# A linear-attention stage prepares its next head pair inside the last wave of the pair ahead, with fewer VectorE passes

## The diff under test

Preparation is split. `pre` (decay gate, rate gate, scans, squared key and the Ln of its norm) runs for the first pair ahead of everything, and for the other three inside the phase `(2,None)` of the pair ahead. `main` is what is left between the pairs. Three sums are taken differently: the squared and the scaled key are made by ScalarE (Square and Copy with a scale per partition) and not by VectorE; the bounds on norm and variance go into the bias of ScalarE's Ln, which reads PSUM itself, so two VectorE passes that copied PSUM go; and a matrix `centre` (identity minus 1/64 within a head) gives the centred output in PSUM in one product, whose square ScalarE reads there. The staged copies of weights, parameters and values by GpSimd go. The gate product now waits until VectorE has read the centred output, since it takes its banks.

```diff
-            between(0, None)
+            pre(0)
+            main(0, None)
             for m in range(PAIRS):
-                waves(m)
-                between(m + 1 if m + 1 < PAIRS else None, m)
+                for back, front in PHASES:
+                    phase(m, back, front)
+                main(m + 1 if m + 1 < PAIRS else None, m)
...
# ScalarE: pre is key_squares, decay_gate, rate_gate, norm_log; in phase(m, back, front):
+                if front is None and m + 1 < PAIRS:
+                    key_squares(m + 1)
+                    decay_gate(m + 1)
                 if back is not None:
                     act.wait_ge(sm["mh_done"], qb + 1)
...
                 if front is None:
+                    if m + 1 < PAIRS:
+                        rate_gate(m + 1)
+                        norm_log(m + 1)
                     store_y()
...
# TensorE: main, and phase(m, back, front)
+                    spread(centre[:, :], slice(0, P), at_rt[:, 1, 0:W1], 3).then_inc(sm["mean_done"], 1)
...
+                    pe.wait_ge(sm["yc_ready"], f + 1)
+                    spread(head_ones[:, :], slice(0, P), y_var, 0).then_inc(sm["var_done"], 1)
                 if p is not None:
                     pe.wait_ge(sm["rk_ready"], p + 1)
+                    pe.wait_ge(sm["log_ready"], 2 * p + 1)
+                    spread(head_ones[:, :], slice(0, P), kh, 0).then_inc(sm["bonus_done"], 1)
+                if f is not None:
+                    pe.wait_ge(sm["ymid_ready"], f + 1)
+                    spread(g2[:, f * P:(f + 1) * P], slice(0, P), pb[:, 13, 1:PBW], 3).then_inc(sm["zg_done"], 1)
...
                     solved(back, qb, 1)
+                if front is None and m + 1 < PAIRS:
+                    decay_low(m + 1)
...
                     transfer(back, qb)
+                if front is None and m + 1 < PAIRS:
+                    rate_low(m + 1)
...
                         state(m, back, c)
+                        if c == 1 and m + 1 < PAIRS:
+                            key_norm(m + 1)
...
# VectorE: main(p, f), and phase(m, back, front)
+                    dve.wait_ge(sm["exp_ready"], 3 * p + 3)
+                    chain.wait(k_step)
+                    k_step = chain.step(dve.tensor_tensor(T1, T7, T3, ALU.mult))
+                    chain.wait(k_step)
+                    dve.scalar_tensor_tensor(T7, query_tile(p), rw_par[:, p, 4:5], T7, ALU.mult, ALU.mult)\
+                       .then_inc(sm["rk_ready"], 1)
+                    chain.wait(b_step)
+                    chain.step(dve.tensor_tensor(T6, T5, T4, ALU.mult))
                     chain.step(dve.scalar_tensor_tensor(T0, T5, -1.0, T0, ALU.mult, ALU.mult))
...
+                    chain.step(dve.tensor_tensor(T2, T2, query_tile(p), ALU.mult))
+                if f is not None:
+                    dve.wait_ge(sm["vroot_ready"], f + 1)
+                    dve.tensor_tensor(thirds(y_mid), PS[:, 3:6, 0:G3], thirds(y_var), ALU.mult)\
+                       .then_inc(sm["ymid_ready"], 1)
+                    dve.wait_ge(sm["ymid_ready"], f + 1)
+                    y_step = chain.step(dve.scalar_tensor_tensor(y_mid[:, :], y_mid[:, :], rw_par[:, f, 5:6], key_tile(f),
+                                                                 ALU.mult, ALU.add))
...
+                    chain(dve.tensor_tensor(thirds(key_tile(p)), PS[:, 0:3, 0:G3], thirds(value_tile(p)), ALU.mult))
                 if f is not None:
                     dve.wait_ge(sm["zg_done"], f + 1)
+                    chain.wait(y_step)
+                    dve.scalar_tensor_tensor(thirds(query_tile(f)), thirds(y_mid), rw_par[:, f, 6:7], PS[:, 3:6, 0:G3],
+                                             ALU.add, ALU.mult).then_inc(sm["gated"], 1)
...
                         new_state(c)
+                        if m + 1 < PAIRS:
+                            scan(m + 1, 3 * c, 3)
```

More of the change, by code:

```diff
@@ L802, in phase @@
                         store_y()
[L804 to L807, removed]
+            act.wait_ge(sm["rw_loaded"], 48)
+            act.wait_ge(sm["gated"], 1)
+            over_pairs(pre, main, phase)
         def rwkv_pool(pool):
@@ L811, in rwkv_pool @@
             pool.wait_ge(sm["gated"], 1)
[L813 to L828, removed]
+            for m in range(PAIRS):
                 for w in range(3):
@@ L851, in between, with pre, main @@
+            def pre(p):
+                decay_low(p)
+                rate_low(p)
+                key_norm(p)
+            def main(p, f):
                 if f is not None:
                     pe.wait_ge(sm["y_stored"], 3 * f + 4)
[L853 removed]
                     pe.wait_ge(sm["s_new"], 17 * f + 17)
[L855 to L857 removed]
@@ L1081, in phase @@
                         outside(m, back)
-            over_pairs(between, waves)
+            over_pairs(pre, main, phase)
         def rwkv_dve(dve, chain):
-            for t in (at_rt[:, :, W1:WP], kt_[:, W1:WP], bt_[:, W1:WP], bonus[:, W1:WP], v_cur[:, W1:WP],
+            for t in (at_rt[:, :, W1:WP], kt_[:, W1:WP], bt_[:, W1:WP], kh[:, W1:WP],
                       decay_end[:, :]):
@@ new lines, in rwkv_dve, with scan @@
+            T0, T2, T1 = at_rt[:, 0, 0:W1], at_rt[:, 1, 0:W1], kt_[:, 0:W1]
+            T3, T4, T5, T6, T7 = pinv[:, 0:W1], bonus[:, 0:W1], kk_[:, 0:W1], bt_[:, 0:W1], kh[:, 0:W1]
+            NC = SEQ // CHUNK + 1
+            scanned = {}
+            def scan(p, first, count):
+                if first == 0:
+                    dve.wait_ge(sm["sg_ready"], 2 * p + 1)
+                for c in range(first, min(first + count, NC)):
+                    c0 = c * CHUNK if c < SEQ // CHUNK else W1 - DEC
+                    scanned[p] = chain.step(dve.tensor_tensor_scan(kt_[:, c0:c0 + CHUNK], ones[:, 0:CHUNK],
+                                                                   at_rt[:, 0, c0:c0 + CHUNK], 0.0, ALU.mult, ALU.add))
@@ L1150, in between @@
-                if f is not None:
-                    chain.wait(end)
-                    end = chain.step(dve.tensor_tensor(y_mid[:, :], y_mid[:, :], tile(f + 4), ALU.add))
-                if p is not None:
-                    k_step = chain.step(dve.tensor_scalar(T1, T4, rc[:, 3:4], rc[:, 7:8], ALU.mult, ALU.add))
-                    chain.wait(b_step)
-                    chain.step(dve.tensor_tensor(T6, T6, T3, ALU.mult))
-                    chain.wait(k_step)
-                    k_step = chain.step(dve.tensor_tensor(T1, T1, tile(p), ALU.mult))
@@ L1160, in between @@
[L1160 to L1168 removed]
+                    dve.wait_ge(sm["affine_ready"], p + 1)
@@ L1289, in phase @@
                         hats(front + 1)
-            def waves(m):
-                hats(0)
-                for back, front in PHASES:
-                    phase(m, back, front)
-            over_pairs(between, waves)
+            over_pairs(pre, main, phase)
         STEPS = PAIRS * BLOCKS
```

203 lines of the change are left out of this document (98 added, 105 removed).

## What the kernel has to compute

```python
w = -jax.nn.softplus(-(w0 + jnp.tanh(wd) @ w2)) - 0.5
a = jax.nn.sigmoid(a0 + ad @ a2);  g = jax.nn.sigmoid(gd) @ g2
kk = heads(k * kk_scale)
kk = kk / jnp.maximum(jnp.sqrt(jnp.sum(kk * kk, axis=-1, keepdims=True)), 1e-12)
kh = heads(k * (1 + (a - 1) * k_a))
decay = jnp.exp(-jnp.exp(heads(w)))
y, wkv = rwkv7_scan(rh, decay, kh, vh, -kk, kk * ah, wkv0)
mean = jnp.mean(y, axis=-1, keepdims=True)
var = jnp.mean(jnp.square(y - mean), axis=-1, keepdims=True)
y = (y - mean) * lax.rsqrt(var + LNX_EPS) * lnx_w + lnx_b
y = y + jnp.sum(rh * kh * r_k, axis=-1, keepdims=True) * vh
out = y.reshape(b, t, C_B) * g
```

## Where the time went without the edit

| | us |
|---|---|
| median of three runs | 3162.52 (3159.8 to 3165.54) |
| the profiled execution | 3155.14 |
| its span, first to last instruction | 3153.3 |
| busy in the span: TensorE, VectorE, GpSimd, ScalarE | 2839.7, 1259.7, 822.7, 741.2 |

### One profiled run, no edit

How to read it: one execution, slowest core, us unless ns; L and a number is a source line. 1 busy time by engine, 2 the same in 40 slices (tenths; PEclk the granted TensorE clock), 3 DMA queues, 4 the chain that set the end, 5 groups by cost and what they waited for, 6 DMA issues and landing times.

```text
span 3153.3 us, 58855 instructions
## 1 busy us (share of the span) xinstructions
PE 2839.7 (90%) x24335; PEld 2696.8 (86%) x24335; DVE 1259.7 (40%) x2432; ACT 741.2 (24%) x1359; POOL 822.7 (26%) x595
## 2 busy tenths in 40 slices
PE   5997658558898999999999999899889999999996
PEld 4996547447588999999999999767889999999996
DVE  5126656655643221211112489985332221121122
ACT  2001232332533212112122320054332111121211
POOL 3121000000034323223233622200343232232245
PEclk9998779889899999999999999999999999999998
DMA  5693000000020111111111211110211111111112
GB/s 124 67 61 50 2 2 4 2 2 4 20 91 34 37 57 40 40 51 40 50 41 40 104 47 47 50 56 1 91 33 40 54 45 42 47 42 45 47 39 72
DMA packets 54004, 138.69 MB, mean 44 GB/s; under 512 B 7248, under 2 KB 23248, under 8 KB 53584
## 3 DMA queue, kind: packets, MB, share of 16 engines
q1 hardware_dynamic: 53840, 136.31, 17.3%
HBM read 119.71 MB, written 16.59 MB: 43 GB/s over the span
## 4 chain that ended last, share of the span: by engine, by line
PE 85%; DVE 9%; ACT 2%; issue 2%; DMA 1%; SPq 0%; ACTq 0%; DVEq 0%; POOL 0%; POOLq 0%
PE PS L321 23%; PE PS L323 23%; PE PS L322 23%; PE PS L1405 2%; PE PS L845 2%; PE PS L1356 2%; PE PS L939 1%; PE PS L1431 1%; DVE zc L1583 1%; PE PS L951 1%; PE PS L891 1%; DVE xx L1280 1%; DVE c_s L1506 1%; PE PS L903 1%; PE PS L954 1%
## 5 line engine op out<-in xcount | busy, mean ns | idle before, releaser
L321 PE MATMUL PS<-h_hi,w_hi 128*128 128x384 f32 (+1 forms) x3456 | 1134.8, 328 | 63.8 <-POOL w_lo L413 26.3
L322 PE MATMUL PS<-h_lo,w_hi 128*128 128x384 f32 (+1 forms) x3456 | 1132.5, 328 | 0.0
L323 PE MATMUL PS<-h_hi,w_lo 128*128 128x384 f32 (+1 forms) x3456 | 1132.1, 328 | 0.0
L413 POOL TENSOR_TENSOR w_lo<-w_raw,w_hi 128x1024 fp32r<-128x1024 f32 (+2 forms) x208 | 469.4, 2257 | 1113.7 <-ACT w_hi L391 1113.7
L321 PEld LDWEIGHTS PS<-h_hi,w_hi 128*128 128x128 f32 x3456 | 652.3, 189 | 65.0 <-issue 64.7
L322 PEld LDWEIGHTS PS<-h_lo,w_hi 128*128 128x128 f32 x3456 | 652.5, 189 | 0.3
L323 PEld LDWEIGHTS PS<-h_hi,w_lo 128*128 128x128 f32 x3456 | 652.3, 189 | 0.0
L391 ACT ACTIVATE w_hi<-w_raw 128x1024 fp32r<-128x1024 f32 (+2 forms) x208 | 201.8, 971 | 915.8 <-PE PS L323 879.3
L683 DVE TENSOR_TENSOR x<-PS,x 128x384 f32 (+1 forms) x240 | 128.4, 536 | 556.4 <-PE PS L323 546.8
L323 PE MATMUL PS<-hid_hi,w_lo 128*128 128x384 f32 (+1 forms) x1056 | 346.9, 328 | 0.0
L321 PE MATMUL PS<-hid_hi,w_hi 128*128 128x384 f32 (+1 forms) x1056 | 346.7, 328 | 0.0
(11 more groups left out here) (255 smaller groups left out, 2761.7 us busy)
## 6 DMA issues: line engine op xcount, KB each, us to landing
w_raw<-in_w_gu SPq DMA_DIRECT2D x88, 512.0 KB, 3.5
w_raw<-in_w_d SPq DMA_DIRECT2D x48, 384.0 KB, 3.2
w_raw<-in_w_e SPq DMA_DIRECT2D x20, 512.0 KB, 9.4
w_raw<-in_w_o SPq DMA_DIRECT2D x20, 512.0 KB, 3.4
x<-in_x SPq DMA_DIRECT2D x4, 1536.0 KB, 9.2
x_home<-x SPq DMA_DIRECT2D x1, 4352.0 KB, 13.9
w_raw<-in_w_oe SPq DMA_DIRECT2D x8, 512.0 KB, 3.5
w_raw<-in_w_d SPq DMA_DIRECT2D x16, 256.0 KB, 2.7
```

What stands on the lines that cost most here:

```text
L321: pe.matmul(out, w_h, a_h, start=k == 0, stop=False)
L322: pe.matmul(out, w_h, a_l, start=False, stop=False)
L323: last = pe.matmul(out, w_l, a_h, start=False, stop=k == kn - 1)
L413: pool.tensor_tensor(w_lo[slot][:, 0:kn, :], w_raw[slot][:, 0:kn, :], w_hi[slot][:, 0:kn, :].bitcast(F32), ALU.subtract).then_inc(sm["w_lo ...
```

## A guess before measuring

Preparation between pairs was taken as bound by a chain of hand-overs. Gains 65.4 (three boundaries), 13.2 (first pair) and 1.2 (last) sum to 79.8: 3155.1 to 3075.3, plus 7.4 carried over, 3083 us; range 3066 to 3105.

## On the chip

Run time went down by 2.5%.

Over four runs each, the kernel took 3163.68 us before (median; 3159.80 to 3165.54) and 3081.65 after (3077.25 to 3088.67): a ratio of 0.9748, 95% interval 0.9736 to 0.9760. The forecast was 3083, range 3066 to 3105. The profiled execution took 3077.25 (span 3075.1) against 3155.14 (span 3153.3).

The account below looks back on a forecast made before the run.

Parts of the forecast that it names:

- Main part 19.4: Between pairs, from S (the end of `store_y`) to the first transpose: 19.4 us against 47.1, per boundary.
- (a): Main part: the variance root stays hidden, ready at S+11.2 to S+13.1, wanted by VectorE at S+13.0.
- (b): Main part: bonus product ready to go at S+9.2, done by S+13.1 even at the lower clock, wanted at S+15.5.
- (c): Main part: gate product, after centred output is read, done by S+16.5, wanted at S+16.8; 1.3 late at lower clock.
- Last wave +5.9: Last wave of a loop, per boundary: the moved steps lengthen the chain, so `store_y` ends 5.9 us later.
- rival (2): More hides: `outside` and the first pair at the higher clock, small waits gone; gain 88, 3075 us; chance 0.06.
- rival (1): Last wave takes more back: later spreads at lower clock, gate product late, first pair slow; 3099 us; chance 0.15.
- First pair -13.2: Preparation ahead of pair one: ends at 333.3 against 346.52, 13.2 us earlier; between 10 and 16.
- Last pair -1.2: End of the last pair: three VectorE passes go, the gate product becomes exposed; the end comes 1.2 us sooner.
- (3): ScalarE table switches: the skill's drain rule (1.38 per switch) holds where a load follows at once; 3091 us; chance 0.03.
- (4): Preparation keeps its length, the same hand-overs standing in another order; 3157 to 3168 us; chance 0.03.
- (5): Slower: TensorE's clock stays at the lower level into the wave loops; 3274 us; chance 0.03.

Follow-up runs that it names:

- first experiment: Against the changed kernel, the steps moved into the last wave stand between the pairs again, the rest stays; 3110.56 us, ratio 0.9844.
- control: The changed kernel measured again, unaltered, beside later edits of it; 3081.34 us, ratio 0.9752.
- experiment with other banks: Against the changed kernel, the first pair's rate product takes three other PSUM banks and does not wait for the decay sigmoid; 3071.60 us in one run.

## Afterwards

### Why the prediction was right

- **That the preparation is a chain of hand-overs, not an engine's sum**: right. The rest of the change gives some 50 us without the move, and the move about 29 on top of it (first experiment); the move without the rest was not run.
- **Main part 19.4**: measured 19.37 to 19.40. Of what had to hide, (a) the root was ready at S+12.5 (forecast S+11.2 to S+13.1) and wanted at S+12.9. (b) The bonus product didn't start when its input was ready (423.96): it had to wait until the variance's Ln had freed the banks (425.05), which the sum had left out; it still ended 1.8 before it was wanted. (c) The gate product ended at S+16.3, wanted at S+16.8. The control shows the other case, 1.2 late. My reason for the higher level, that the bonus product has just run, doesn't hold: there it had run at 2.10, and the gate product took 3.65 behind 2.98 of idle. That all three main parts of the first profile are 19.4 is partly luck; 1.3 had been put into the range.
- **Last wave +5.9**: +4.4, +6.0 and +6.4. The steps came as forecast (load behind the product, `h_all` hidden, norm product between the second and third state step). From the start of the decay product to the end of `store_y` it took 13.90, 15.26 and 13.91; the forecast comes to 15.3. `outside` took 0.92 where it took 1.55, and eight of the nine moved products took 2.10; the second loop's norm product took 2.85. The moved work goes with the higher clock: in all 27 loops that have it, of nine profiles, `outside` took 0.91 or 0.92, and in the 17 without it (those before, those of the first experiment, the last loops) 0.91 to 1.55, in eleven of them 1.32 or more. That is rival (2)'s point, and the main reason why rival (1) didn't come. The rest of the spread from 4.4 to 6.4 lies ahead of the moved steps: the clock in the first 8 us of each loop was 0.63, 0.79 and 1.00 before, and 0.81, 0.79 and 0.80 after, and the second wave's first transpose came 0.8 earlier in the first loop and 1.1 later in the third.
- **First pair -13.2**: measured -10.4, the mis-sized term. I had halved the 5.34 of the twelve joined rows for products that now stand apart; apart they took 3.97 and 4.00, 2.2 more in all, and the start was 0.6 later. The experiment with other banks shows the clock as the cause. The terms as the forecast lists them end at 333.9 and not at 333.3, so at 12.6; the steps behind the norm product took about 0.5 less than listed.
- **Last pair -1.2**: measured -2.1. The variance product took 2.10 and not 2.85; in the control it took 3.68, and the difference was -0.3.
- **The rivals.** (3), the drain: after the load at 414.88, which ends at 416.16, the first exponential starts at 416.18, and the load ahead of the first sigmoid reads alike; no drain shows. The 1.38 of drain that the Trainium skill ("ScalarE: Activation LUTs", "What ACT_TABLE_LOAD costs") adds to a switch isn't borne out by any row here. The load at 421.27 is followed by 1.19 of idle, which the forecast named as a sign of being wrong; but its Ln starts when the variance product has ended (423.70), so this is a wait and no drain. (4) is out by the main parts. (5), the clock low into the loops: only in their first 8 us (0.79 to 0.81), as before the change; as a whole the three loops stand at 0.98, 0.96 and 0.98.

The close agreement of the sum owes something to luck. Terms cancel: 2.8 too much at the first pair, 0.9 too little at the last, 0.8 too much for the loops, 0.4 too little in the main parts. The medians lie 4.4 above the profiled execution after the change, and 8.5 before it. The forecast carried 7.4 over, so it was 2.0 too low for the profiled execution (3075.3 against 3077.25) and 1 too high for the median. And the control's profile has a gain of 74.8 by its rows, 5 less than the forecast's sum.

### What to carry to other kernels

When the stretch between two loops has no busy engine, write its chain of hand-overs down with S as its zero, and check each hidden step against the time at which it is wanted, with its products at either clock. Moving such a chain into the gaps of a loop pays twice if it also keeps TensorE's clock up. A product that stands behind idle time can have either level, so put the lower one into the range: here the gate product took 2.10 or 3.6 to 4.0. Read in the instruction order which table loads carry a wait. The one ahead of the first sigmoid does (two waits stand ahead of its activation), and a small activation of its own ahead of that wait takes the load out of the chain; the loads ahead of the two Ln carry none and ran early without help.

### What the hardware showed that I had not expected

- One clock level falls on different products from run to run: in the changed kernel the gate product took 2.10 in one execution and 3.65 in another, behind 0.57 and 2.98 of idle. The same main part was 19.37 or 20.57, and the shorter one was the one whose variance product ran slower (3.30 against 2.07).
- A table load that carries a wait in the program is exposed even where its engine has nothing else to do: 2.16 idle, then 1.28 of load, behind a product that took 2.10. A load that carries none doesn't inherit the wait of its activation: the one at 421.27 starts with the end of the activation ahead of it, and its Ln waits alone, for 1.19. One activation of 0.20 ahead of the wait took 1.28 out of the chain.
- Work moved into a loop's last wave went with the higher clock for what follows: `outside` took 0.91 or 0.92 in 27 of 27 loops with the moved steps, and in 6 of 17 without.
